# A decoder layer on eight cores: merge stage by two token groups with the output projection inside it, scores of the differential attention in pairs, loads ahead

## The chip, the cores and the metric

The program runs on all 8 cores of one Trainium2 chip. Each core works on two of the 16 sequences, with no exchange between cores. The metric is device time in microseconds of the slowest core. TensorE (PE) multiplies, VectorE (DVE), ScalarE (ACT) and GpSimd (POOL) do the rest, SyncE (SP) only issues transfers.

## What is computed

One decoder layer with two token mixers beside each other, a gated merge, an output projection, LayerNorm, a SwiGLU feed-forward and a second LayerNorm. Cut to what the change touches:

```python
y_a = native_sparse_attention(x)     # compressed + selected + window, gated, (B, S, 512)
# mixer B, differential attention: two softmax maps of one head, head dim 64
s = einsum('bqhcd,bkhcd->bhcqk', q, k) * 64 ** -0.5        # c = 0, 1
p = softmax(where(k_pos <= t, s, NEG))
o = einsum('bhqk,bkhe->bqhe', p[:, :, 0] - lam * p[:, :, 1], v)   # v: 128 wide
y_b = rms_norm(o) * norm_g * (1 - lambda_init)
# merge and output
gm = sigmoid(g_merge).reshape(B, S, 2, D)
merged = gm[:, :, 0] * (y_a @ w_branch_a) + gm[:, :, 1] * (y_b @ w_branch_b)
h = layer_norm(alpha * x + merged @ w_o)
g, u = split(h @ w_gate_up)
out = layer_norm(alpha * h + (silu(g) * u) @ w_down)
```

D is 1024, S is 2048, the feed-forward is 2816 wide. Matmuls are in bf16 with sums in float32.

## The kernel before

Every core runs the same stages for sequence 0 and then for sequence 1. Each engine's program is written out by hand, in order. What one engine needs of another is a wait on a semaphore, so an engine stands still at its first unmet wait and everything behind it in its program stands too. The order of the work is set by lists that all engines walk through (`nsa_steps`, `diff_steps`, `FF_HEAD`, `FF_AFTER`).

**Projections** (`pe_np`, L664 on) and then the **sparse attention** (`pe_na`, `nsa_steps` at L226). The sparse attention has 248 steps per sequence. In each, PE makes up to 1024 columns of scores (L877), ACT takes their exponentials (L977), POOL masks some of them (L1003 to L1011), and three steps later PE multiplies them with the values (L898, L901). DVE closes a head (L1047 to L1103). Between these, `fill` puts pieces of the projections that the differential attention needs: 56 tiles of eight 512-column matmuls (L941 for the first 16 tiles, which use the value weights `wdv`, L949 for the rest), two or three matmuls per step. ACT copies each finished tile out of PSUM (L1170). The first filling stands in step 8, and POOL loads `wdv` as its first action in this stage (L985), after the barrier between the stages.

**Differential attention** (`pe_da` L1182, `act_da` L1264). It has 144 steps per sequence, from `diff_steps` (L341). A step scores one block of keys (or up to two masked ones) for both maps of a head: two matmuls of 64 rows and up to 512 columns (L1194), into one of two pairs of PSUM banks, `2 * (n % 2)`. ACT takes one exponential over both (L1273). PE's order in step n is the scores of n, then the values of step n - 3 (L1210, eight matmuls of 128 rows and 129 columns), and around them a slot: every three steps hold either a merge gate (eight 512-column matmuls, L1224, in pieces of 3, 3 and 2; ACT makes a tanh of it, L1282) or a turn (four transposes, L1238) of a head's finished output. A turn waits for DVE's last operation on that output (`ydb`, L1368), and stands at the first slot that comes 10 or more steps after the head's last. Gates and turns share PSUM bank 7, so each waits until ACT has emptied it.

**Merge** (`pe_mg` L1382). 16 iterations, each with two 1024-deep gate projections of 512 tokens (L577), and four branch products (L1405, L1413) for two 128-channel pieces of the merged rows `MT`. The channel pair is the outer loop and the token group of 512 the inner: `i, tg = p // 4, p % 4`. ACT makes two sigmoids (L1428, L1430), DVE six operations (L1447 to L1453), with two buffers each for the products `mt0` and `mt1`.

**Output projection** (`pe_wo` L1506). Only after the whole merge do 16 tiles of 128 tokens follow. Each tile is 16 matmuls (L1530), and then goes through a chain over four engines: DVE adds the residual (L1569) and takes the statistics (L1476 to L1479), ACT subtracts the mean (L1484), POOL multiplies with the gain (L1497), DVE scales and shifts (L1503), ACT casts to bf16 (L1550, `hbf`), PE transposes (L1513), ACT copies into `h1T` (L1556). PE does the transposes of tile tt - 3 behind the matmuls of tile tt. Behind tiles 8, 9, 12, 13, 16 and 17 of this count it puts a feed-forward tile (L1614, L1619: gate and up, eight 512-column matmuls each; ACT's silu L1659, DVE's product L1683). A feed-forward tile needs the four transposed tiles of its token group. The order of the first twelve is `FF_HEAD`.

**Feed-forward** (`pe_ff`, from L1621). Two halves of 44 gate-up tiles and a down projection. Weights `wgub` come in three buffers; POOL loads the fourth piece after the last tile that reads the first one (L1596), which is tile 9 of the first half; tile 12 is its first reader.

## Time and profile before

| | us |
|---|---|
| median of 3 runs | 2789.86 |
| the 3 runs | 2670.80, 2789.86, 3036.67 |
| the profiled execution, its own time | 2671.68 |
| its span on the slowest core | 2670.2 |
| spans of the eight cores | 2654.4 to 2670.2 |

The span runs from the first to the last instruction on the slowest core, here core 1; 1.5 us of the execution's time lie around it. In rows of the timeline a group of matmuls is given by its start and a duration that runs to the modelled end of its last one, which overlaps the next group: for how long PE is held, the distance of two starts counts. "PEclk" is the mean granted clock of TensorE, where 1.00 is 2.4 GHz and half of it is 1.2 GHz.

### The profile page before, as it was taken

The page shows a single profiled execution, that of the slowest core. Times are in us where ns is not written, and L with a number is a line of the kernel's source. Part 1 is how long each engine was busy: PE and PEld are TensorE (multiplying, and loading weights), DVE is VectorE, ACT ScalarE, POOL GpSimd, SP SyncE. Part 2 cuts the span into 40 slices and gives each one's busy share as a digit, 9 for nine tenths or more (in the row PEclk, how much of TensorE's full clock was granted, in tenths as well). Part 3 has the DMA queues.
Part 4 walks back from the last instruction along what each step waited for, and adds up shares of the span by engine and source line. Part 5 has one row for each costly group of instructions (what it writes and reads, how often), then busy time and mean ns, then how long its engine had stood idle before and what let it go on. Part 6 is the DMA issues. An engine that isn't in the chain of part 4 may idle for free.

```text
span 2670.2 us, 50086 instructions; the slowest of 8 cores (2654.4 to 2670.2 us)
## 1 busy us (share of the span) xinstructions
PE 2436.6 (91%) x16544; PEld 1228.2 (46%) x16544; DVE 1214.6 (45%) x2616; ACT 1235.0 (46%) x1994; POOL 797.0 (30%) x1427
## 2 busy tenths in 40 slices
PE   4979899889998899999979888999999989999998
PEld 2455455444444444444435444544444444444443
DVE  3755652344557312211685565524435662122137
ACT  2358879777315310011524787987772252101112
POOL 1133443333107400010741444433330262000118
PEclk9989999999999999999989899999999999999999
DMA  9620121601304352051664201224013316311502
GB/s 186 80 29 2 17 24 15 88 10 13 76 9 95 69 70 32 8 76 24 169 144 55 29 6 19 26 36 63 9 13 79 64 34 89 40 16 16 83 16 119
DMA packets 177479, 136.93 MB, mean 51 GB/s; under 512 B 89168, under 2 KB 162000, under 8 KB 176720
## 3 DMA queue, kind: packets, MB, share of 16 engines
q0 software_dynamic: 158736, 70.14, 22.5%
q1 hardware_dynamic: 18496, 63.59, 7.6%
q8 instruction: 144, 2.36, 0.4%
q14 instruction: 103, 0.84, 0.1%
HBM read 183.38 MB, written 16.78 MB: 75 GB/s over the span
## 4 chain that ended last, share of the span: by engine, by line
PE 76%; DVE 11%; issue 5%; ACT 4%; DMA 2%; POOL 1%; DVEq 1%; POOLq 0%; ACTq 0%; SPq 0%
PE ps L1645 11%; PE ps L1614 11%; PE ps L1619 11%; PE ps L577 8%; PE ps L877 6%; PE ps L1210 4%; PE ps L949 4%; PE ps L1224 4%; PE ps L901 3%; PE ps L1530 3%; PE ps L1194 2%; PE ps L1405 2%; PE ps L1413 2%; PE ps L941 2%; DMA xf<-x 1%
## 5 line engine op out<-in xcount | busy, mean ns | idle before, releaser
L977 ACT ACTIVATE PT<-ps 128x512 bf16<-128x512 f32 (+1 forms) x912 | 476.9, 601 | 113.9 <-PE ps L877 107.5
L1659 ACT ACTIVATE sgt<-ps 128x512 bf16<-128x512 f32 x176 | 105.1, 597 | 625.9 <-PE ps L1614 625.9
L1683 DVE TENSOR_TENSOR AT<-ps,sgt 128x512 bf16<-128x512 f32 x176 | 121.8, 692 | 504.1 <-PE ps L1619 473.6
L1614 PE MATMUL ps<-h1T,wgub 128*128 128x512 bf16 x1408 | 337.7, 383 | 5.8 <-DMA wgub<-wgu 5.8
L1619 PE MATMUL ps<-h1T,wgub 128*128 128x512 bf16 x1408 | 334.1, 380 | 0.0
L1273 ACT ACTIVATE DT<-ps 128x1024 bf16<-128x1024 f32 (+1 forms) x288 | 276.5, 979 | 99.4 <-PE ps L1194 98.0
L1645 PE MATMUL ps<-WDN,AT 128*128 128x512 bf16 x1408 | 306.8, 379 | 0.0
L1596 POOL DMA_DIRECT2D wgub<-wgu x44 | 38.8, 882 | 713.2 <-PE ps L1619 572.5
L1007 POOL TENSOR_SCALAR_AFFINE_SELECT PT<-PT 128x128 bf16<-128x128 bf16 x512 | 148.8, 314 | 319.0 <-ACT PT L977 318.7
L1614 PEld LDWEIGHTS ps<-h1T,wgub 128*128 128x128 bf16 x1408 | 138.1, 99 | 172.1 <-issue 11.5
L1619 PEld LDWEIGHTS ps<-h1T,wgub 128*128 128x128 bf16 x1408 | 138.4, 98 | 168.4 <-issue 4.0
L1645 PEld LDWEIGHTS ps<-WDN,AT 128*128 128x128 bf16 x1408 | 137.2, 98 | 162.8
L877 PE MATMUL ps<-Tq,KE 96*128 96x512 bf16 (+3 forms) x640 | 188.3, 357 | 8.8 <-ACT PT L977 3.6
L949 PE MATMUL ps<-xT,dwbuf 128*128 128x512 bf16 x640 | 191.7, 385 | 0.0
L1210 PE MATMUL ps<-VD,DT 128*128 128x129 bf16 x2176 | 179.6, 223 | 8.4 <-DVE ac L1339 5.4
L901 PEld LDWEIGHTS ps<-VSW,PT 128*128 128x128 bf16 x3296 | 153.0, 99 | 70.4 <-issue 22.4
L901 PE MATMUL ps<-VSW,PT 128*128 128x65 bf16 x3296 | 175.0, 195 | 10.9 <-POOL PT L1007 5.8
L1210 PEld LDWEIGHTS ps<-VD,DT 128*128 128x128 bf16 x2176 | 134.5, 99 | 73.2 <-issue 51.3
L577 PE MATMUL ps<-xT,wbuf 128*128 128x512 bf16 x640 | 144.3, 386 | 21.5 <-SPq L570 11.1
L1224 PE MATMUL ps<-xT,mwbuf 128*128 128x512 bf16 x512 | 146.1, 388 | 8.7 <-ACT gth L1282 8.6
L1339 DVE COPY ac<-ps 128x387 f32<-128x387 f32 (+1 forms) x96 | 43.6, 509 | 178.1 <-PE ps L1210 177.1
L1530 PE MATMUL ps<-WO,MT 128*128 128x512 bf16 x512 | 119.8, 391 | 0.0
(193 smaller groups left out, 3411.7 us busy)
## 6 DMA issues: line engine op xcount, KB each, us to landing
wgub<-wgu POOLq DMA_DIRECT2D x44, 512.0 KB, 5.5
xf<-x SPq DMA_DIRECT2D x32, 512.0 KB, 4.9
z2acc<-x SPq DMA_DIRECT2D x32, 512.0 KB, 7.0
out<-z2acc SPq DMA_DIRECT2D x32, 512.0 KB, 2.7
WDN<-wdn POOLq DMA_DIRECT2D x44, 256.0 KB, 13.4
mwbuf<-wgm POOLq DMA_DIRECT2D x32, 256.0 KB, 4.9
wbuf<-wn POOLq DMA_DIRECT2D x20, 256.0 KB, 8.7
dwbuf<-wd POOLq DMA_DIRECT2D x20, 256.0 KB, 5.1
```

The lines of the kernel that those rows point to most:

```text
L577: mm = pe.matmul(pb(bank)[0:width, :], lhsT=w[:, k, :], rhs=xT[:, k, tg * 512:(tg + 1) * 512], start=k == 0, stop=k == 7)
L877: mm = pe.matmul(pb(bank)[:, off % 512:off % 512 + c1 - c0], lhsT=left, rhs=right, start=True, stop=True)
L901: mm = pe.matmul(pb(acc)[:, 65 * qb:65 * qb + 65], lhsT=p_, rhs=VSW[:, kb, v0 + g, 0:65], start=opens and c == c0, stop=closes and c + 128 ...
L949: mm = pe.matmul(pb(fill_bank(m)), lhsT=dwbuf[i][:, k, :], rhs=xT[:, k, tg * 512:(tg + 1) * 512], start=k == 0, stop=k == 7)
L977: act.activation(out=PT[n % NPT][:, 512 * i:512 * i + w], in_=pb(bank)[:, 0:w], func=AF.Exp, scale=0.125).then_inc(*tick("nexp", (s, n, i)))
L1210: mm = pe.matmul(pb(4 + i // 3)[:, i % 3 * 129:i % 3 * 129 + 129], lhsT=DT[n % NDT][:, p0:p0 + 128], rhs=VD[:, kb, st["H"], 0:129], start= ...
L1224: mm = pe.matmul(pb(7), lhsT=mwbuf[t % 4][:, k, :], rhs=xT[:, k, tg * 512:(tg + 1) * 512], start=k == 0, stop=k == 7)
L1273: act.activation(out=DT[n % NDT][:].rearrange("p (c q) -> p c q", c=2)[:, :, 0:w], in_=ps[:, b:b + 2, 0:w], func=AF.Exp, scale=0.125).then ...
L1530: mm = pe.matmul(pb(b + hf), lhsT=MT[:, kc, tt * 128:(tt + 1) * 128], rhs=WO[:, kc, hf * 512:(hf + 1) * 512], start=kc == 0, stop=kc == 7)
L1614: mm = pe.matmul(pb(b), lhsT=wgub[j % 3][:, k, 0:128], rhs=h1T[:, k, cs], start=k == 0, stop=k == 7)
L1619: mm = pe.matmul(pb(b + 1), lhsT=wgub[j % 3][:, k, 128:256], rhs=h1T[:, k, cs], start=k == 0, stop=k == 7)
L1645: mm = pe.matmul(pb(b + hf), lhsT=AT[:, jj, tt * 128:(tt + 1) * 128], rhs=WDN[:, jj, hf * 512:(hf + 1) * 512], start=jj == 0, stop=jj == 10)
```

## The change

1. The merge runs over pairs of token groups: first all channels for tokens 0 to 1023, then for 1024 to 2047 (`MERGE`). The gate weights of the merge are therefore loaded twice.
2. In iterations 8 to 15 of the merge PE also makes output tiles 0 to 7, in banks 6 and 7, and from iteration 10 on their transposes. ACT, DVE and POOL have the operations of the LayerNorm between those of the merge. `mt0` and `mt1` have one buffer each. The remaining 8 output tiles follow, with transposes of tile tt - 2 now, and a feed-forward tile behind each of tiles 9 to 15; two more stand behind the last transposes but one.
3. The first 8 feed-forward tiles use one pair of PSUM banks. One of the three `wgub` buffers is loaded during the merge, and the shift vector `lnb` as well; for this the tiles lie elsewhere in SBUF.
4. In the differential attention PE makes the scores of two steps in a row, and turns come 13 instead of 10 steps after the head's last.
5. In the sparse attention the filling begins in step 0, with four matmuls per step for the first three tiles; its first 16 tiles end at step 57 instead of 71, and the others start at step 76 instead of 74. `wdv` is loaded in the stage before.

```diff
 def nsa_steps(s):
+    def pieces(m):
+        if m < 3:
+            return (4, 4)
+        if m < 16:
+            return (2, 2, 2, 2)
+        return (2, 1, 2, 1, 2) if m < 24 else (3, 3, 2) if m % 2 else (2, 2, 2, 2)
-    n = 8
+    n = 0
...
-            n = 74
+            n = 76
...
-FF_HEAD = [(0, 0), (1, 0), (0, 1), (1, 1), (0, 2), (1, 2), (2, 0), (2, 1), (2, 2), (0, 3), (1, 3), (2, 3)]
-FF_AFTER = [8, 9, 12, 13, 16, 17]
+FF_HEAD = [(0, 0), (0, 1), (1, 0), (1, 1), (2, 0), (2, 1), (0, 2), (1, 2), (2, 2), (0, 3), (1, 3), (2, 3)]
+FF_AFTER = [9, 10, 11, 12, 13, 14, 15]
+MERGE = [(i, tg) for pair in range(2) for i in range(4) for tg in (2 * pair, 2 * pair + 1)]
...
-            if todo and n >= todo[0][1] + 10:
+            if todo and n >= todo[0][1] + 13:
...
 def pe_da(s):
+            if n < len(steps) and n % 2 == 0:
+                scores(n)
+                scores(n + 1)
             if n < len(steps):
-                scores(n)
...
 def pe_mg(s, turn):
-        for p in range(16):
-            i, tg = p // 4, p % 4
+        for p, (i, tg) in enumerate(MERGE):
...
+            if p >= 10:
+                pe_wo_turn(s, p - 10)
             for n, m, b in ((ready, i, 4), (full, i + 4, 2)):
...
+            if p >= 8:
+                pe_wo_tile(s, p - 8)
 def act_mg(s):
+            if p >= 10:
+                act_wo_cast(s, p - 10)
             act.wait_ge(*at("gm0", (s, n)))
...
+            if p >= 10:
+                act_wo_keep(s, p - 10)
+            if p >= 9:
+                ln_centre(z(p - 9), mv[(p - 9) % 4], (s, "wo", p - 9))
+        ln_centre(z(7), mv[3], (s, "wo", 7))
 def dve_mg(s):
+            if i and p >= 9:
...
+                ln_shift(z(p - 9), rstd[(p - 9) % 4], lnb, (s, "wo", p - 9))
+            if i and p >= 8:
+                dve_wo_tile(s, p - 8)
 def pool_mg(s):
+            if p == 2:
+                ff_weights(s, 0)
+            if p >= 8:
...
+                ln_root(mv[(p - 8) % 4], rstd[(p - 8) % 4], (s, "wo", p - 8))
+                ln_gain(z(p - 8), lng, (s, "wo", p - 8))
 def pe_wo(s):
+        for tt in range(8, NTT):
+            pe_wo_tile(s, tt)
+            pe_wo_turn(s, tt - 2)
             if tt in FF_AFTER:
                 pe_ff_tile(s, 0, FF_AFTER.index(tt))
+        pe_wo_turn(s, 14)
+        pe_ff_tile(s, 0, 7)
+        pe_ff_tile(s, 0, 8)
+        pe_wo_turn(s, 15)
 def act_wo(s):
+        for tt in range(8, NTT):
+            act_wo_cast(s, tt - 2)
+            act_wo_keep(s, tt - 2)
             if tt in FF_AFTER:
                 act_ff_tile(s, 0, FF_AFTER.index(tt))
+            ln_centre(z(tt), mv[tt % 4], (s, "wo", tt))
```

PE in the middle of the differential attention, before: `ps<-QD,KD` are scores (x2 is one step), `ps<-VD,DT` values, `ps<-xT,mwbuf` a merge gate.

```order
L1210 MATMUL ps<-VD,DT_156 128x129 x8
L1224 MATMUL ps<-xT,mwbuf_196 128x512 x3
L1194 MATMUL ps<-QD,KD 128x512 x2
L1210 MATMUL ps<-VD,DT_157 128x129 x8
L1224 MATMUL ps<-xT,mwbuf_196 128x512 x3
L1194 MATMUL ps<-QD,KD 128x512 x2
L1224 MATMUL ps<-xT,mwbuf_196 128x512 x2
L1210 MATMUL ps<-VD,DT_158 128x129 x8
L1194 MATMUL ps<-QD,KD 128x512 x2
```

PE in the middle of the differential attention, changed (L1210 are now the scores, L1226 the values, L1240 the gate).

```order
L1226 MATMUL ps<-VD,DT_161 128x129 x8
L1226 MATMUL ps<-VD,DT_156 128x129 x8
L1240 MATMUL ps<-xT,mwbuf_192 128x512 x3
L1210 MATMUL ps<-QD,KD 128x512 x4
L1226 MATMUL ps<-VD,DT_157 128x129 x8
L1240 MATMUL ps<-xT,mwbuf_192 128x512 x5
L1226 MATMUL ps<-VD,DT_158 128x129 x8
L1210 MATMUL ps<-QD,KD 128x512 x4
L1226 MATMUL ps<-VD,DT_159 128x129 x8
```

The scores of two steps stand together, and the values and gate pieces of two steps follow them.

PE in one of the last merge iterations and at the start of the output projection, before (`ps<-YA,WA` and `ps<-YB,WB` are branch products, `ps<-WO,MT` output tiles, `ps<-ident,hbf` transposes).

```order
L1405 MATMUL ps<-YA,WA 128x512 x4
L1413 MATMUL ps<-YB,WB 128x512 x4
L1530 MATMUL ps<-WO,MT 128x512 x64
L1513 MATMUL ps<-ident,hbf_212 128x128 x8
L1530 MATMUL ps<-WO,MT 128x512 x16
L1513 MATMUL ps<-ident,hbf_213 128x128 x8
```

PE in one of the last merge iterations, changed.

```order
L593 MATMUL ps<-xT,mwbuf_193 128x512 x8
L593 MATMUL ps<-xT,mwbuf_194 128x512 x8
L1590 MATMUL ps<-ident,hbf_210 128x128 x8
L1424 MATMUL ps<-YA,WA 128x512 x4
L1432 MATMUL ps<-YB,WB 128x512 x4
L1424 MATMUL ps<-YA,WA 128x512 x4
L1432 MATMUL ps<-YB,WB 128x512 x4
L1573 MATMUL ps<-WO,MT 128x512 x16
```

Four output tiles stood in a row before the first transposes; now an iteration of the merge lies between two tiles.

ACT at the start of the output projection, before: `z2acc<-z2acc,mv` is the centring, `hbf<-z2acc` the cast, `h1T<-ps` the copy after the transposes, `sgt` a silu.

```order
L1484 ACTIVATE z2acc<-z2acc,mv_204 128x1024
L1550 CAST hbf_213<-z2acc 128x1024
L1556 COPY h1T<-ps 128x8x128
L1484 ACTIVATE z2acc<-z2acc,mv_205 128x1024
L1550 CAST hbf_212<-z2acc 128x1024
L1556 COPY h1T<-ps 128x8x128
```

ACT in the last merge iteration and the first tiles behind it, changed (`sg` are the sigmoids).

```order
L1609 CAST hbf_211<-z2acc 128x1024
L1451 ACTIVATE sg_184<-ps 128x512
L1453 ACTIVATE sg_186<-ps 128x512
L1613 COPY h1T<-ps 128x8x128
L1529 ACTIVATE z2acc<-z2acc,mv_203 128x1024
L1529 ACTIVATE z2acc<-z2acc,mv_204 128x1024
L1609 CAST hbf_210<-z2acc 128x1024
L1613 COPY h1T<-ps 128x8x128
L1529 ACTIVATE z2acc<-z2acc,mv_201 128x1024
L1609 CAST hbf_211<-z2acc 128x1024
```

The centring of tile 7 stands ahead of the cast of tile 6, at the one place where two centrings follow each other; after it each tile's cast comes before the next centring.

## Rows read from the trace of the kernel before

**Rows 1.** The page's second part: granted clock of TensorE in 40 slices

```profile
PEclk9989999999999999999989899999999999999999
```

**Rows 2.** Stretches: length; PE, PEld, DVE, ACT, POOL busy (x instructions); PEclk, DMA share, GB/s

```profile
475.80:688.20 212.40, 191.28 (x1724) 102.43 (x1724) 87.75 (x240) 159.94 (x191) 77.85 (x140) 0.97 0.29 36
688.20:800.50 112.30, 110.88 (x518) 50.27 (x517) 67.19 (x110) 20.97 (x34) 4.93 (x7) 1.00 0.22 48
800.50:927.50 127.00, 109.30 (x577) 51.53 (x575) 73.48 (x96) 57.77 (x61) 70.75 (x57) 0.96 0.37 78
...
2113.00:2241.00 128.00, 110.75 (x577) 51.98 (x575) 73.42 (x96) 57.76 (x61) 70.12 (x56) 0.95 0.29 64
```

**Rows 3.** Waits of PE in the output projection, 800.5 to 928

```profile
PE ps L1513 <- ACT hbf L1550: 14.5, 8, 3.6
PE ps L1614 <- DMA wgub<-wgu: 3.2, 1, 3.2
```

**Rows 4.** Timeline of PE there: start, us, instructions, idle before and releaser

```profile
879.46 3.62 PE L1530 MATMUL ps<-WO,MT 128*128 128x512 bf16 x16
882.91 0.61 PE L1513 MATMUL ps<-ident,hbf 128*128 128x128 bf16 x8
883.36 3.62 PE L1530 MATMUL ps<-WO,MT 128*128 128x512 bf16 x16
```

**Rows 5.** One tile's operations on DVE, ACT and POOL there

```profile
807.72 1.22 DVE L1569 SCALAR_TENSOR_TENSOR z2acc<-z2acc,ps 128x1024 f32<-128x1024 f32 x1 [0.52 <-PE ps L1530]
...
810.74 1.15 ACT L1484 ACTIVATE z2acc<-z2acc,mv 128x1024 f32<-128x1024 f32 x1 [2.30 <-DVE mv L1479]
...
812.03 2.35 POOL L1497 TENSOR_TENSOR z2acc<-z2acc,lng 128x1024 f32<-128x1024 f32 x1 [0.17 <-ACT z2acc L1484]
...
828.35 1.28 DVE L1503 SCALAR_TENSOR_TENSOR z2acc<-z2acc,rstd,lnb 128x1024 f32<-128x1024 f32 x1 [0.32 <-POOL z2acc L1497]
...
829.78 1.04 ACT L1550 CAST hbf<-z2acc 128x1024 bf16<-128x1024 f32 x1 [0.51 <-DVE z2acc L1503]
```

**Rows 6.** Identity and sigmoid on ACT in the projection stage, 138 us

```profile
138.11 0.19 ACT L738 ACTIVATE GT<-ps 128x24 f32<-128x24 f32 x1
138.20 0.47 ACT L728 ACTIVATE xh<-ps,hb 128x254 f32<-128x254 f32 x1
```

**Rows 7.** Timeline of PE in the differential attention

```profile
571.40 0.39 PE L1194 MATMUL ps<-QD,KD 64*128 64x512 bf16 x2
571.73 0.63 PE L1210 MATMUL ps<-VD,DT 128*128 128x129 bf16 x8
572.19 0.81 PE L1224 MATMUL ps<-xT,mwbuf 128*128 128x512 bf16 x3
...
573.70 0.62 PE L1210 MATMUL ps<-VD,DT 128*128 128x129 bf16 x8
574.25 0.39 PE L1194 MATMUL ps<-QD,KD 64*128 64x512 bf16 x2
...
579.31 0.39 PE L1194 MATMUL ps<-QD,KD 64*128 64x384 bf16 x4
579.63 0.63 PE L1210 MATMUL ps<-VD,DT 128*128 128x129 bf16 x8
```

**Rows 8.** Waits of PE in the differential attention of sequence 1, 1790 to 2001

```profile
PE ps L1238 <- DVE ydb L1368: 7.0, 4, 2.3
```

**Rows 9.** Exponentials of three steps on ACT, differential attention

```profile
576.56 2.86 ACT L1273 ACTIVATE DT<-ps 128x1024 bf16<-128x1024 f32 x3
```

**Rows 10.** PE at the start of the sparse attention

```profile
158.27 0.48 PE L898 MATMUL ps<-VC,PT 128*128 128x97 bf16 x4 [1.46 <-POOL PT L1003]
158.56 1.05 PE L877 MATMUL ps<-Tq,KW 96*128 96x512 bf16 x3
160.53 0.49 PE L898 MATMUL ps<-VC,PT 128*128 128x97 bf16 x4 [0.92 <-DVE ysum L1055]
```

**Rows 11.** The same columns in the sparse attention, 222 to 246

```profile
222.00:246.00 24.00, 23.43 (x250) 13.19 (x247) 12.88 (x52) 22.75 (x46) 10.32 (x34) 1.00 0.01 2
```

More of the change, by code:

```diff
@@ L288, in nsa_steps @@
         if m == 16:
-            n = 74
+            n = 76
         k = 0
-        for piece in ((2, 2, 2, 2), (2, 1, 2, 1, 2), (3, 3, 2))[0 if m < 16 else 1 if m < 24 else 2 * (m % 2)]:
+        for piece in pieces(m):
             out[n]["fill"] = (m, k, k + piece)
@@ L1471, in sp_mg @@
         sp.wait_ge(*at("dy", (s, 15)))
+        sp.dma_start(out=lnb[:], in_=D["ln1_b"]).then_inc(*land("lnb", s))
         for tt in range(8):
@@ new lines, in turn_bank, with pe_wo_turn @@
+    def turn_bank(t_):
+        return 6 if t_ < 6 else 6 + t_ % 2
+    def pe_wo_turn(s, t_):
+        pe.wait_ge(*at("hbf", (s, t_)))
+        if t_ <= 7:
+            pe.wait_ge(*at("zt", (s, min(t_ + 1, 7))))
+        if t_ == 6:
+            pe.wait_ge(*at("h1T", (s, 5)))
+        if t_ >= 8:
+            pe.wait_ge(*at("h1T", (s, t_ - 2)))
+        for k in range(8):
+            mm = pe.transpose(out=pbf(turn_bank(t_))[:, k * 128:(k + 1) * 128], in_=hbf[t_ % 2][:, k * 128:(k + 1) * 128],
+                              identity=ident[:])
+        mm.then_inc(*tick("hpose", (s, t_)))
@@ L1615, in pe_ff_tile @@
         mm.then_inc(*tick("ffg", (s, half, m)))
-        if before >= 0 and not (half == 0 and m in (5, 6)):
+        if before >= 0 and not (half == 0 and m in (8, 9)):
             pe.wait_ge(*at("AT", (s, half, before)))
@@ L1630, in pe_ff @@
         for half in range(2):
-            for m in range(0 if half else len(FF_AFTER) + 1, 44):
+            for m in range(0 if half else FF_DONE, 44):
                 pe_ff_tile(s, half, m)
@@ L1662, in act_ff @@
         for half in range(2):
-            for m in range(0 if half else len(FF_AFTER) + 1, 44):
+            for m in range(0 if half else FF_DONE, 44):
                 act_ff_tile(s, half, m)
@@ L1687, in dve_ff @@
         for half in range(2):
-            for m in range(0 if half else len(FF_AFTER), 44):
+            for m in range(0 if half else FF_DONE, 44):
                 dve_ff_tile(s, half, m)
```

186 lines of the change are left out of this document (94 added, 92 removed).

## The prediction

> **What bounds the kernel.** I read the page first, then the stretches, then PE's waits and its timeline where it waits. TensorE's granted clock is at full level (2.4 GHz) in most slices [rows 1]. In the stretches PE is the busiest engine: 191.28 of 212.40 us in the differential attention, 110.88 of 112.30 in the merge, 109.30 of 127.00 in the output projection [rows 2]. So each us that PE stands still counts, and each us that PE is held counts, as long as no other engine is close behind. The output projection is the worst stretch: PE idles 127.00 - 109.30 = 17.7 us, and a mean clock of 0.96 over 127 us costs about 0.04 x 127 = 5.1 us more. That is 22.8 us in sequence 0, and by the same sum 17.25 + 6.4 = 23.6 us in sequence 1 [rows 2]. 14.5 us of the idle time are waits for `hbf`, 3.2 for `wgub` [rows 3].
>
> **Merge and output projection.** The matmuls stay the same: 16 iterations, 16 output tiles, transposes, feed-forward tiles. Moved is what lies between. An output tile holds PE for 882.91 - 879.46 = 3.45 us [rows 4]; a merge iteration for 6.9 us (16 in 112.30) [rows 2], and transposes take 0.45 us (882.91 to 883.36) [rows 4]. A new iteration is thus 6.9 + 3.45 + 0.45 = 10.8 us.
>
> The chain behind an output tile is 1.22 for the sum, about 1.7 for the statistics (the gap to the centring's release, 0.21 us aggregation with it), 1.15 centring, 2.35 gain, 1.28 shift, 1.04 cast [rows 5], with five hand-overs of some 0.1 us: some 9.2 us. In the new merge the transposes of a tile stand 10.8 + 3.45 = 14.3 us after its matmuls, so 5 us of slack. Queues: DVE has 67.19 / 16 = 4.2 us of merge operations per iteration [rows 2], 0.2 more for the waits that one buffer in place of two brings, and 1.22 + 1.7 + 1.28 of the tile: 8.6 of 10.8 us. POOL has 2.35 + 1 of it, ACT 20.97 / 16 = 1.3 for the sigmoids, 1.15 + 1.04, and the copy, as long as the cast: 4.5. I go through iteration p from its start: DVE's sum of tile p - 9 at 0.1, statistics to 3.0, ACT's copy behind the transposes 4.1 to 5.1, centring to 6.25, gain to 8.7, while DVE's merge runs to 9.4; then shift to 10.7, cast at the head of the next iteration, needed 2.4 us later. Nothing of PE waits. The merge itself has almost no idle time to lose (1.4 us of 112.30).
>
> Behind the merge I find four places where PE still waits. (a) ACT's centring of tile 7 stands ahead of the cast of tile 6. Tile 7 ends 3.45 us behind the last branch product; sum and statistics take it to 6.5, centring to 7.7, cast to 8.7; PE reaches the transposes at 6.9: 1.9 us. (b) The transposes of tile 14 stand one feed-forward tile after output tile 15: DVE's sum, statistics and shift end 4.3 us after it, cast 5.4, PE is there at 3.9: 1.6. (c) Feed-forward tile 9 stands directly behind the last transposes and needs ACT's copy, which I put at the cast's 1.04 [rows 5] with hand-overs: 1.2. (d) The wait for `wgub` stays, since `FF_HEAD` still has tile 9 as the last reader of the first piece and tile 12 as the next one's first: 3.2 [rows 3], and 1.5 for the clock behind it. Sum 9.4 us, against 22.8 and 23.6. Gain 13.4 + 14.2 = 27.6; I take 27. Bounds: nothing waits, 46; the transposes wait as they do now but for the first four, 10.
>
> Transfers: 8 more gate pieces, and `wgub`, are issued by POOL, behind a gain of a tile at worst, two iterations (21.6 us) ahead of their reader. SP's loads of residual tiles 8 to 15 were released one by one and are now released together behind the last product with `WB`; the first must land within 7 us. Each is 0.5 MB. I take nothing for them; if the first is 3 us late, DVE is late once, 2 us per sequence, which the 10 holds.
>
> A rule speaks against this stage. ACT now alternates sigmoid with centring (an identity with bias). In the trace both alternate in the projection stage 0.09 us apart, with no table load between [rows 6]. The Trainium skill, ScalarE: Activation LUTs, section What ACT_TABLE_LOAD costs, puts a switch between table sets at 2.66 us; were these two sets, ACT would need 2 x 2.66 more in each iteration, 9.8 of 10.8 us. The row decides: one set.
>
> **Differential attention.** Scores use 64 rows, everything else 128. Two 512-column scores run beside each other on the two halves of the rows: from start to the next start it is 571.73 - 571.40 = 0.33 us; four (384, 384, 128, 128 columns) take 579.63 - 579.31 = 0.32. One 512-column matmul takes 0.216 (16 in 3.45), so the pair is 0.22 and the change of form 0.11. Values hold PE 0.46 before a gate piece (571.73 to 572.19) but 0.55 before scores (573.70 to 574.25), so the change back costs 0.1 [rows 7]. Two steps' scores in a row save one change each way, 0.2 us per pair; 72 pairs x 0.2 = 14.4 us per sequence at most.
>
> How much counts depends on ACT. Three exponentials in a row take 2.86 us, 0.95 each [rows 9]; a tanh or a copy of half the width adds, as an estimate from that, 0.5 every three steps: 3.35. A slot with a gate holds PE 3 x (0.33 + 0.56) + 8 x 0.216 = 4.4 us now, 4.1 then: above ACT, so 32 such slots bring 9.6 us. A slot with a turn holds PE 2.9 now, 2.6 then: ACT bounds it, saving nothing. What goes there is the wait for `ydb`, 7.0 us per sequence [rows 8], since turns come 3 steps (some 4 us) later than before and the longest such wait is 2.3. I count 6. Against it: PE starts the second scores of a pair only when the exponential before last is out. With scores at 0, the second exponential ends at 2.45, or 3.0 with a tanh between, and PE is at these scores at 2.7 + 0.2. So 0.1 to 0.2 us in each pair with a tanh, and some lag in turn slots: 2 us. Net 9.6 + 6 - 2 = 13.6, I take 14 per sequence, 28. Bounds: 4 (pairing cancelled by waits, half of `ydb`) to 21 (14.4 + 7) per sequence.
>
> **Sparse attention.** In steps 58 to 71 PE had 0.43 us of filling per step, and ACT a copy for every fourth. In 222 to 246, mostly such steps, PE is busy 23.43 and ACT 22.75 of 24 us [rows 11]: taking 6 us off PE lets ACT bound, and that has 1.3 us of slack in 24 plus 4 copies of 0.47 less: about 2 us. In the first eight steps the filling falls into gaps of PE. There the clock is at 1.2 GHz: three matmuls of 512, 384 and 128 columns take 1.05 us [rows 10]. Filling costs 0.86 us per step at 2.4 GHz, 1.73 at 1.2. A step there takes about 2 us (158.27 to 160.53 [rows 10]), bound by DVE's head closing (`ysum`), so it fits at the higher level and barely not at the lower. With PE busy through those gaps I expect the higher level for longer, worth 1.5 us. Sum 3.5, twice 7. Bounds: -2 (cold filling in the way) to 6 per sequence.
>
> **Sum.** 27 + 28 + 7 = 62. From the execution's own 2671.68 (span 2670.2 and 1.5 around it): 2609.7, I say 2610. The median of the three runs, 2789.86, lies 118 us above that execution, the lowest run, 2670.80, beside it. The forecast is for that lowest level.
>
> **Rivals.** (1) The waits move instead of going: engines in the merged stage hold each other up. The four-engine chain has 5 us of slack on paper, DVE 2.2. If each of the six transposes in the merge waited 2 us, that is 24 in both sequences: 2634. For: DVE and ACT both serve two chains in order. Against: no step in my walk is later than PE. (2) Pairing yields nothing: two bank pairs are both taken at a pair's start, and ACT falls idle or late. Then 22 of the 28 go: 2632. For: ACT is busy 159.94 of 212.40 [rows 2] and its work comes in bursts. Against: 2.7 us of PE per pair against 2.45. (3) Slower: the same place, but each pair waits for one whole exponential, 0.95 x 72 x 2 = 137 us; with 34 from the other parts, 29 for the changes of form and 14 for `ydb` saved: 2671.7 - 77 + 137 = 2732. It decides once PE's work between pairs is below two exponentials with tanh and hand-over, 3.0; mine is 2.7 to 2.9, so it bites at the edge only. (4) More goes than I count: the clock stays up and (a) to (d) shrink: 2590. (5) The clock falls as PE gets denser: if the merge and the output projection, 2 x 220 us of PE [rows 2], ran at the 0.8 that the lowest slice of the middle shows [rows 1], 440 x 0.25 = 110 us more: 2720. The densest stretch here, the merge with 110.88 of 112.30 us busy, has clock 1.00 while all eight cores run it [rows 2]. The Trainium skill, TensorE: Matmul & The Clock Gate, section Seeing it yourself, says that a die with three or more cores in dense matmuls is held to 13/16 of the clock, which would make of the 440 us 102 more. The trace disagrees: that merge is not slowed.
>
> **Numbers.** Forecast 0.62, (1) 0.12, (2) 0.14, (3) 0.02, (4) 0.08, (5) 0.02. Range 2582 to 2645. 2% is 53.4 us, about what a measurement of this kernel can tell from no change: 2618.2. The forecast lies 8 us beyond it, so some 0.53 of its 0.62 is faster, with (4) and a little of (1) and (2): 0.62. Same 0.34, slower 0.04.
>
> **What would show it.** Output tiles inside the merge without a wait of PE for `hbf`; about 10 us of idle time and clock between the last branch product and feed-forward tile 12, with (a) 1.9 and (d) 3.2 to be seen; differential attention near 198 us instead of 212, no waits for `ydb`, four score matmuls in 0.55 us; sparse attention 3 us shorter. Wrong: new waits of PE for exponentials above 3 us per sequence, waits for `hbf` inside the merge, or a clock near 0.8 in dense stretches.

## The result, and the profile after

The changed kernel took 2651.64 us in its profiled execution and 2697.59 us in the median of five runs (2650.72 to 2945.94); the kernel before, on the same chip, took 2673.99 (2669.74 to 3036.67). Some executions are longer, with a lower mean granted clock on the cores of one die or of both (down to 0.81); the ratios leave them out, and of `e3_cast`, profiled in such an execution, only the undisturbed cores 4 to 7 are read. The ratio of the changed kernel is 0.9924, with a 95% interval of 0.9895 to 0.9953: faster by 0.8%, within 2%. The forecast was 2610, with a range of 2582 to 2645; the gain was 20 us in place of 62.

The first thing to read is a table by stage. Each stage runs from its first matmul to the next stage's first (first score of the sparse attention, first score of the differential attention, first product with `WA`, first down product), in us, median of the eight cores; 0 and 1 are the sequences. The middle stage holds the merge, the output projection and the first half of the feed-forward up to its down product.

```
                  ahead  sparse0 diff.0 merge+0  rest0  sparse1 diff.1 merge+1  tail   slowest core
before            153.2   322.4  215.6   344.6   425.5   322.5  215.2   345.1   317.0   2670.2
after             154.8   325.5  207.5   338.6   425.4   326.6  206.3   337.3   317.0   2650.2
forecast, change            -3.5   -14    -13.5             -3.5   -14    -13.5
measured, change   +1.6    +3.1   -8.1    -6.0    -0.1    +4.1   -8.9    -7.8     0
```

No part came out as forecast: merge and output gave 13.8 us of 27, the differential attention 17.0 of 28, and the sparse attention cost 7.2 where a gain of 7 was forecast, which is the largest miss. (Medians of stages do not add up exactly to the median span.) On core 1, the slowest, merge+ went only from 348.2 to 343.3 and from 349.3 to 345.5.

**Merge and output.** Three stretches of core 1, sequence 0, then two of sequence 1: the first eight merge iterations, the iterations with tiles inside (sequence 0 alone), and what is behind. Columns as in [rows 2].

```profile
686.80:748.00 61.20, 56.73 (x252) 24.78 (x251) 34.43 (x53) 9.91 (x17) 9.24 (x11) 0.94 0.67 120
748.00:828.00 80.00, 80.00 (x408) 37.69 (x407) 67.16 (x80) 27.97 (x35) 23.56 (x25) 1.00 0.15 15
828.00:935.00 107.00, 98.44 (x492) 46.15 (x491) 51.88 (x66) 41.12 (x46) 50.89 (x45) 0.95 0.50 102
1987.90:2050.00 62.10, 53.15 (x238) 23.49 (x237) 31.82 (x49) 9.97 (x17) 9.23 (x11) 0.92 0.58 112
2133.00:2240.00 107.00, 97.38 (x501) 45.63 (x500) 51.94 (x67) 41.84 (x47) 51.06 (x45) 0.98 0.47 92
```

The second row is the walk of the prediction, and it holds: PE is busy for 80.00 of 80.00 us. The old merge was a stretch without idle time to speak of (110.88 of 112.30 in [rows 2]); its first half now has 4.5 us of it and 9.0 in sequence 1. The waits of PE, 686 to 1030, then of sequence 1, 1987 to 2334 (us in all, times, longest):

```profile
PE ps L1590 <- ACT hbf L1609: 5.7, 2, 3.6
PE ps L593 <- DMA mwbuf<-wgm: 3.1, 2, 2.0
PE ps L1684 <- ACT h1T L1613: 1.5, 1, 1.5
PE ps L1684 <- DMA wgub<-wgu: 1.3, 1, 1.3
...
PE ps L593 <- DMA mwbuf<-wgm: 7.5, 1, 7.5
PE ps L1590 <- ACT hbf L1609: 5.8, 2, 4.0
```

The 14.5 us for `hbf` of [rows 3] are 5.7 now, in two places, (a) and (b) of the prediction. (A wait of 1.4 us for `ydb` in each sequence was there before as well.) New is the wait for `mwbuf`, the gate pieces. The DMA issues of 686 to 735 (count, size each, median us from issue to landing) show it:

```profile
z2acc<-x SPq DMA_DIRECT2D x8, 512.0 KB, 13.4
mwbuf<-wgm POOLq DMA_DIRECT2D x6, 256.0 KB, 14.3
wgub<-wgu POOLq DMA_DIRECT2D x1, 512.0 KB, 24.1
```

The median of six hides the two pieces that PE waits for. They are issued at 694.46 and 696.38, just behind the start of SP's loads at 693.10. Their time to landing, in sequence 0 and in sequence 1 (us, least, median, most), and PE at the first of them:

```profile
DMA to landing us min/median/max: 20.2/21.3/22.3
DMA to landing us min/median/max: 25.2/25.5/25.7
...
714.95 2.92 PE L593 MATMUL ps<-xT,mwbuf 128*128 128x512 bf16 x8 [2.04 <-DMA mwbuf<-wgm]
```

And place (a), in two timelines: PE, and DVE ahead of it with POOL's gain of that time (start, us, then [idle before <- who ended it]).

```profile
839.35 1.01 PE L1590 MATMUL ps<-ident,hbf 128*128 128x128 bf16 x8 [3.63 <-ACT hbf L1609]
840.15 6.19 PE L1573 MATMUL ps<-WO,MT 128*128 128x512 bf16 x16
```

```profile
827.98 2.61 DVE L1481 TENSOR_TENSOR MT<-mt,mt 128x512 bf16<-128x512 f32 x1
...
832.09 0.69 DVE L1481 TENSOR_TENSOR MT<-mt,mt 128x512 bf16<-128x512 f32 x1
...
827.70 2.35 POOL L1542 TENSOR_TENSOR z2acc<-z2acc,lng 128x1024 f32<-128x1024 f32 x1 [0.59 <-ACT z2acc L1529]
```

The wait is 3.63 us, not 1.9, and the tile behind it takes 6.19 us for 16 matmuls that take 3.62 in [rows 4]: 2.6 us more at the lower clock. The same sum of two gated products takes 0.69 us at 832.09, and 2.61 at 827.98, while POOL's gain runs. Inside the merge PE does not wait for this, but little is left. In the last merge iteration ACT's cast and PE's transposes of the same tile stand as follows:

```profile
823.32 1.05 ACT L1609 CAST hbf<-z2acc 128x1024 bf16<-128x1024 f32 x1 [6.57 <-DVE z2acc L1548]
...
824.75 0.61 PE L1590 MATMUL ps<-ident,hbf 128*128 128x128 bf16 x8
```

The cast is out 0.4 us before the transposes begin; the prediction's walk had 2.4.

**Sparse attention.** Counting exponentials from the stage's first and lining up both traces, core 1 of sequence 0 is 4.4 us ahead of before at exponential 156 and 3.9 behind at 228; little changes after that. The stretch from exponential 120 to 228, columns as in [rows 2], first of before, then of after:

```profile
247.00:317.00 70.00, 59.52 (x629) 33.42 (x628) 42.44 (x101) 58.79 (x118) 28.11 (x70) 0.95 0.18 17
```

```profile
246.20:320.70 74.50, 62.74 (x625) 34.97 (x624) 41.79 (x101) 58.27 (x116) 26.70 (x69) 0.90 0.15 15
```

As many matmuls keep PE busy 3.2 us longer, at a mean granted clock of 0.90 in place of 0.95, and idle time grows by 1.3. PE's waits for DVE's closings in this stretch, before, then after:

```profile
PE ps L898 <- DVE r L1036: 2.7, 2, 1.6
PE ps L901 <- DVE ytmp L1101: 1.9, 1, 1.9
PE ps L898 <- DVE ysum L1055: 1.1, 1, 1.1
...
PE ps L946 <- DVE ybf L1119: 4.8, 2, 2.7
PE ps L915 <- DVE ysum L1071: 2.8, 2, 2.2
```

Four waits of up to 1.9 us, 5.7 in all, have become four of up to 2.7, 7.6 in all. The loss lies where the rotary tiles run. In 222 to 246, the stretch that had 1.3 us of ACT slack in [rows 11], now:

```profile
222.00:246.00 24.00, 20.37 (x224) 11.92 (x222) 13.47 (x52) 20.68 (x42) 11.39 (x36) 0.97 0.01 2
```

**Differential attention.** The waits of PE in sequence 0, 479.1 to 686.6:

```profile
PE ps L1226 <- DVE ac L1357: 7.4, 6, 1.9
PE ps L1210 <- ACT DT L1291: 5.5, 13, 0.6
```

The wait for `ydb` of [rows 8] is gone from this stage. In its place the scores wait for exponentials (5.5 us in 13 waits) and the values for `ac`. The unit of the saving is right: four 512-column scores in a row take 0.54 us (575.97 to 576.51) where two pairs took 2 x 0.33 [rows 7], and values ahead of a gate 0.45 where they took 0.55 ahead of scores.

### The profile page after: what moved, and what is told of

Its sections match the earlier page's. It is cut to its first block, busy times and chain, and to the rows that moved or that the text cites. A ratio compares the mean times of both kernels' runs of the same rounds, so it can differ in the third digit from the quotient of the medians.

```text
span 2650.2 us, 50152 instructions; the slowest of 8 cores (2625.1 to 2650.2 us)
## 1 busy us (share of the span) xinstructions
PE 2416.2 (91%) x16544; PEld 1229.4 (46%) x16544; DVE 1241.0 (47%) x2616; ACT 1228.8 (46%) x1994; POOL 800.2 (30%) x1443
## 4 chain that ended last, share of the span: by engine, by line
PE 74%; DVE 9%; issue 5%; ACT 5%; DMA 4%; POOL 2%; DVEq 0%; POOLq 0%; ACTq 0%; SPq 0%
PE ps L1715 11%; PE ps L1684 11%; PE ps L1689 11%; PE ps L593 7%; PE ps L894 6%; PE ps L966 4%; PE ps L1573 4%; PE ps L918 3%; PE ps L1240 3%; PE ps L1226 3%; ACT DT L1291 2%; PE ps L1210 2%; DMA mwbuf<-wgm 2%; PE ps L958 2%; PE ps L1424 2%
## 5 line engine op out<-in xcount | busy, mean ns | idle before, releaser
L1291 ACT ACTIVATE DT<-ps 128x1024 bf16<-128x1024 f32 (+1 forms) x288 | 269.1, 978 | 96.7 <-PE ps L1210 95.8
L1226 PE MATMUL ps<-VD,DT 128*128 128x129 bf16 x2176 | 169.9, 222 | 17.6 <-DVE ac L1357 14.7
L1226 PEld LDWEIGHTS ps<-VD,DT 128*128 128x128 bf16 x2176 | 134.6, 98 | 78.5 <-issue 51.7
L593 PE MATMUL ps<-xT,wbuf 128*128 128x512 bf16 x640 | 144.9, 388 | 20.6 <-SPq L586 10.8
L1240 PE MATMUL ps<-xT,mwbuf 128*128 128x512 bf16 x512 | 139.2, 386 | 8.6 <-ACT gth L1300 7.8
L593 PE MATMUL ps<-xT,mwbuf 128*128 128x512 bf16 x512 | 120.9, 391 | 10.6 <-DMA mwbuf<-wgm 10.6
```

The lines of the kernel that those rows point to most:

```text
L593: mm = pe.matmul(pb(bank)[0:width, :], lhsT=w[:, k, :], rhs=xT[:, k, tg * 512:(tg + 1) * 512], start=k == 0, stop=k == 7)
L1226: mm = pe.matmul(pb(4 + i // 3)[:, i % 3 * 129:i % 3 * 129 + 129], lhsT=DT[n % NDT][:, p0:p0 + 128], rhs=VD[:, kb, st["H"], 0:129], start= ...
L1240: mm = pe.matmul(pb(7), lhsT=mwbuf[t % 4][:, k, :], rhs=xT[:, k, tg * 512:(tg + 1) * 512], start=k == 0, stop=k == 7)
L1291: act.activation(out=DT[n % NDT][:].rearrange("p (c q) -> p c q", c=2)[:, :, 0:w], in_=ps[:, b:b + 2, 0:w], func=AF.Exp, scale=0.125).then ...
```

## The experiments

The ratios are to the kernel before, in the same job; stages are read as above. Where no ratio stands, one execution's stages are read. Kernels that do the same in a stage differ there by up to 3 us from run to run.

**1. Where the sparse attention lost.**

```diff
-            n = 76
+            n = 74
```

> The changed kernel with the rotary tiles of the sparse attention starting at step 74 again, instead of 76; the early start of the fill stays. Theory: the sparse attention runs 4.5 us ahead of before until exponential 158 and then loses 8 us, because the rotary tiles, two steps later, meet the closings of the heads on DVE. Then sparse attention is 317 to 321 us per sequence (325.3 and 326.7 in the changed kernel, 322.0 and 323.5 before), the whole time falls by 8 to 16 us against the changed kernel, to some 2640. Rival: the loss comes from the early fill itself, which leaves steps 58 to 71 empty, or from something else; then it stays within 1 us of 325 and 327.

Measured: 2641.27 us, ratio 0.9871 (0.9842 to 0.9899), sparse attention 321.7 and 322.1. The shift of the rotary tiles by two steps cost 3.8 and 4.5 us. The exponentials 120 to 228 of core 1:

```profile
247.60:316.60 69.00, 58.69 (x625) 32.87 (x624) 42.68 (x101) 58.01 (x116) 28.36 (x69) 0.96 0.17 17
```

The clock is back at 0.96, PE 4 us less busy. But the size was off: 317 to 321 was expected, since I took the lead of 4.4 us at exponential 156 for a gain. Most of it was work put off. Against before, the early filling gives 0.7 and 0.4 us in the median core; on core 3, sequence 0, it is 1.1 us in the first 12 exponentials and 1.3 at the stage's end.

**2. The gate pieces.** SP's loads start in iteration 4, two tiles per iteration, the first `wgub` piece in iteration 6.

```diff
-            if p == 2:
+            if p == 6:
                 ff_weights(s, 0)
...
+        sp.wait_ge(*at("gm1", (s, 9)))
         sp.dma_start(out=lnb[:], in_=D["ln1_b"]).then_inc(*land("lnb", s))
         for tt in range(8):
+            if tt and tt % 2 == 0:
+                sp.wait_ge(*at("gm1", (s, 9 + tt)))
             z_load(s, tt)
```

> The changed kernel with SP's loads of lnb and of the residual tiles 0 to 7 held back to iteration 4 of the merge and then let go two by two, and POOL's load of the first wgub piece at iteration 6 instead of 2. Theory: the gate pieces land late (14.3 and 17.2 us) since they share the DMA engines with 4 MB of residual tiles and 0.5 MB of wgub. Then the waits for mwbuf (3.1 us in sequence 0, 7.5 in sequence 1) fall below 1 us each, the clock stays up behind them, and the merge stage is 5 us shorter in sequence 0 and 9 us in sequence 1: 2637 in all. Rival 1: the pieces are late for their own number or for other cores' traffic; then the waits stay above 2 and 5 us. Rival 2: the wait moves to the residual tiles, which DVE needs from iteration 8 on: PE then waits inside the merge for zt, as long as it gained.

Measured: 2634.86 us, ratio 0.9856 (0.9820 to 0.9893); merge+ 333.6 and 334.6, with the slowest cores at 335.1 and 336.4 in place of 343.3 and 345.5. On core 1 no wait for `mwbuf` is left in either sequence. The first four pieces, issued before SP's loads begin, and all six of 684 to 731:

```profile
DMA to landing us min/median/max: 4.0/4.6/4.9
...
mwbuf<-wgm POOLq DMA_DIRECT2D x6, 256.0 KB, 4.8
```

The two pieces that took 20.2 and 22.3 us take 4.0 and 4.6: the 4 MB of residual tiles (and `wgub`) beside them made them late. The sixth piece, now issued beside such loads, takes 13.0, but its reader comes later. Rival 2 fails too: PE waits for none of the tiles. The Trainium skill, DMA: Bandwidth & Descriptors, section Queues, rings and completion order, says that each DMA engine takes turns between the queues it has work for, packet by packet. These rows agree: a small transfer of one queue is slowed by large ones of another.

**3. The cast ahead of the centring.** ACT's centring of tile 7 goes behind the cast of tile 6.

> The changed kernel with ACT's centring of output tile 7 behind its cast of tile 6 instead of ahead of it. Theory: PE's wait of 3.6 us (sequence 0) and 4.0 us (sequence 1) in front of the transposes of tile 6 is the centring, which waits for DVE's statistics of tile 7. Then that wait falls to 1 us or less, and with it goes the half clock behind it (2.6 and 1.7 us): the whole is 8 to 11 us shorter than the changed kernel, some 2641. Rival: the cast of tile 6 waits for DVE's shift anyway, since DVE is late by the slow sum of the last gated product (2.6 us in place of 0.7); then the wait falls by less than 1 us each.

Measured: ratio 0.9896 (0.9866 to 0.9925), merge+ 339.0 and 340.1: nothing gained. PE on core 5:

```profile
830.37 0.61 PE L1589 MATMUL ps<-ident,hbf 128*128 128x128 bf16 x8
830.81 3.62 PE L1572 MATMUL ps<-WO,MT 128*128 128x512 bf16 x16
838.27 1.01 PE L1589 MATMUL ps<-ident,hbf 128*128 128x128 bf16 x8 [3.84 <-ACT hbf L1608]
```

Both the theory and the rival miss: the wait at tile 6 went, and one of 3.84 us came at tile 7. PE has 3.45 + 0.45 + 3.45 = 7.35 us of work between tile 7 and its transposes, and the chain takes 7.35 + 3.84 = 11.2. So the order on ACT only decided where the wait shows; what remains is too little work of PE between a tile and its transposes, once no merge iteration lies between. Experiment 5 tests this.

**4. Pairs and turns apart.** Scores are issued step by step again, turns at 13 steps kept.

```diff
-            if n < len(steps) and n % 2 == 0:
-                scores(n)
-                scores(n + 1)
             if n < len(steps):
+                scores(n)
```

> The changed kernel with the scores of the differential attention issued step by step again, not in pairs; the turns stay 13 steps behind. It separates the pairing from the turns. Theory: the pairing saves changes of the matmul's form (0.2 us per pair), but part of it is lost to waits of the scores for the exponentials before last (11.6 us in both sequences against 2.0 before); then without it a differential attention takes 209 to 213 us, 3 to 6 more than the changed kernel's 207.7 and 205.9, and most of that stage's gain is the pairing's; the turns have 3 to 6 of it. Rival: the pairing yields nothing, all of the 8 to 9 us are the later turns (ydb); then this stage stays at 206 to 208 us.

Measured: ratio 0.9916 (0.9888 to 0.9944); the stage takes 209.9 and 210.0. The later turns had 5.7 and 5.2 us, as forecast (6); the pairs only 2.4 and 3.7 of a forecast 7.6, so the expectation that most of the gain is the pairs' missed. In the other kernels with pairs and late turns the stage takes up to 208.3 and 208.1, so the pairs' worth is uncertain by 1 to 2 us. The reverse, pairs with turns at 10 steps (`f4_turn10_72` below), took 213.8 and 214.5, above the 212 to 213 expected: the pairs alone give 1.8 and 0.7. The two parts do not add up independently, since with pairs the later turns give 6.3 and 8.2.

**5. The order behind the merge.** With `e1_rot74` and `e2_loads` in it:

```diff
-FF_AFTER = [9, 10, 11, 12, 13, 14, 15]
+FF_AFTER = [8, 10, 11, 12, 13, 14, 15]
...
-            pe_wo_turn(s, tt - 2)
             if tt in FF_AFTER:
                 pe_ff_tile(s, 0, FF_AFTER.index(tt))
-        pe_wo_turn(s, 14)
+            pe_wo_turn(s, tt - 2)
         pe_ff_tile(s, 0, 7)
+        pe_wo_turn(s, 14)
         pe_ff_tile(s, 0, 8)
```

ACT and DVE follow in the same order.

> The changed kernel with three things together: rotary tiles from step 74, the later loads of e2_loads, and a new order behind the merge: the first feed-forward tile stands ahead of the transposes of tile 6 (none in the next iteration), each later one ahead of the transposes of its iteration, also that of tile 14; ACT's centring of tile 7 stands behind the cast of tile 6. Holding that centring back alone moved PE's wait of 3.6 us from the transposes of tile 6 to those of tile 7 (3.8 us), since PE is there 7.4 us behind output tile 7 and the chain of sum, statistics, centring, gain, shift and cast takes 11.2. Theory: with 10.8 us of PE work in between both waits go, and that of tile 14 (2.1 us) too; with the clock behind them some 8 us per sequence: merge, output and first half of the feed-forward fall from 333.6 and 334.6 (e2_loads, medians of the cores) to 325 to 328. Sparse attention as in e1_rot74, 322. The whole: 2612 to 2620. Rival: DVE, with sum, statistics, shift and product, 4.9 us of 7.4, is the bound there; then the waits move on to tiles 8 to 10 and the stage stays above 330.

Measured: 2620.24 us, ratio 0.9818 (0.9798 to 0.9837); merge+ 326.4 and 326.6, as expected. The stretch from tile 7's sum on, and the wait for `hbf` of core 1 in 684 to 1012:

```profile
817.00:900.00 83.00, 80.27 (x431) 38.47 (x429) 50.13 (x65) 39.41 (x44) 42.56 (x34) 1.00 0.40 102
```

```profile
PE ps L1592 <- ACT hbf L1611: 0.4, 1, 0.4
```

Of 5.7 us for `hbf` 0.4 is left and the clock stays at 1.00. DVE was not the bound.

**6. Gain and exponentials cut.** In one kernel POOL's gain covers one column for tiles 0 to 7, and exponentials half their width from step 30 on; in the next one exponentials are cut alike, scores go one by one, and the filling is that of before, with the rotary tiles from step 74. Both leave out a part of the computation.

```diff
+            w = w if n < 30 else w // 2
             act.activation(out=DT[n % NDT][:].rearrange("p (c q) -> p c q", c=2)[:, :, 0:w], ...
```

> The changed kernel with two parts of the computation left out: POOL's product with the gain for output tiles 0 to 7 is made for one column instead of 1024, and from step 30 of the differential attention on each exponential covers half its width. (A) Theory: DVE's sum of the gated products takes 2.61 us instead of 0.69 in each merge iteration in which POOL's gain runs beside it; without the gain all take 0.69 and PE's wait ahead of the transposes of tile 6 falls from 3.6 to 1.7 or less. Rival: the sum is slow for another reason (its operands, ACT beside it): then it stays at 2.6. (B) Theory: behind the first head, ACT bounds the differential attention in bursts (turns, tanh), which is where the 0.2 us per pair go; with half the exponentials ACT has slack, and against the same kernel without pairs (f3) the steps 36 to 143 are 6 to 10 us shorter. Rival: DVE's closing of a row group (the wait of the next group's values for ac) bounds them; then the distance between paired and unpaired stays below 3 us.

> The changed kernel with the scores of the differential attention one by one, half the width of each exponential left out from step 30 on (as f2), and the filling of the sparse attention as before (start at step 8, value weights loaded at that stage's start). (B) see f2: the counterpart without pairs. (C) Theory: the early start of the filling is worth 1 us in a sequence at most and its earlier load of the value weights costs 1.6 us ahead of the sparse attention in sequence 0 (154.8 against 153.2); then this kernel has sparse attention 322.4 and 322.5 and 153.2 ahead of it, as before, and early filling is worth nothing. Rival: the 1.6 us are chance or another part of the change; then they stay.

(A) The sum on DVE, and PE ahead of the transposes of tile 6, on core 1 without the gain:

```profile
816.39 0.69 DVE L1482 TENSOR_TENSOR MT<-mt,mt 128x512 bf16<-128x512 f32 x1
...
826.24 0.61 PE L1593 MATMUL ps<-ident,hbf 128*128 128x128 bf16 x8 [2.12 <-ACT hbf L1612]
826.68 3.62 PE L1576 MATMUL ps<-WO,MT 128*128 128x512 bf16 x16
```

2.61 us became 0.69, in all such iterations. The wait of 3.63 us became 2.12, more than the 1.7 expected, and the clock didn't fall behind it. Tile 6's own gain, cut as well, is not what its cast had waited for: in the changed kernel that tile's shift ends at 833.98, and the cast begins at 837.96, behind the centring of tile 7. The forecast's 1.9 for (a) was near the truth for a DVE without POOL beside it. The Trainium skill, SBUF — State Buffer, section Who interferes with whom, says that a VectorE instruction with two inputs in SBUF contends with a GpSimd instruction that reads SBUF, and that the pair of ports they share is locked for the whole of the one that comes first. The changed kernel's trace agrees; the first of the seven such places of sequence 0, beside the last one, shown above:

```profile
762.35 0.69 DVE L1479 TENSOR_TENSOR mt<-ps,KD 128x512 f32<-128x512 f32 x1
763.14 2.14 DVE L1481 TENSOR_TENSOR MT<-mt,mt 128x512 bf16<-128x512 f32 x1
...
762.39 2.35 POOL L1542 TENSOR_TENSOR z2acc<-z2acc,lng 128x1024 f32<-128x1024 f32 x1 [1.16 <-ACT z2acc L1529]
```

This sum starts 0.75 us into a gain and takes 2.14, the last one 0.28 us into one and takes 2.61; both end 0.54 us behind the gain's end (765.28 against 764.74, 830.59 against 830.05), wherever they started. One in sequence 1, at 2111.39, starts with its gain and takes 2.89. The product at 762.35, with one input in PSUM, takes its 0.69 us beside the gain.

(B) Whole stages, with half the exponentials: 196.7 and 195.8 paired, 204.9 and 204.9 one by one. The pairs are worth 8.2 and 9.1 us here, against 2.4 and 3.7 with whole exponentials. By steps, lining up the exponentials on core 1: from step 36 to 143 the pairs gain 7.8 and 7.5 us here, 0.0 and 2.3 with whole ones (against core 4 of `e4_unpaired`). PE's wait for ACT's `DT` falls from 5.5 to 0.9, that for `ac` stays:

```profile
PE ps L1226 <- DVE ac L1358: 7.6, 6, 1.7
PE ps L1210 <- ACT DT L1292: 0.9, 2, 0.5
```

The stage on core 1, sequence 0, columns as in [rows 2]: whole exponentials one by one (`e4_unpaired`) and in pairs (the changed kernel), then half exponentials one by one and in pairs:

```profile
482.60:692.50 209.90, 191.33 (x1741) 102.08 (x1742) 90.74 (x251) 160.64 (x193) 77.71 (x140) 0.99 0.28 37
479.10:686.80 207.70, 184.42 (x1741) 104.73 (x1742) 91.49 (x251) 158.42 (x193) 77.57 (x140) 0.97 0.30 37
478.50:683.70 205.20, 191.19 (x1740) 101.91 (x1741) 91.14 (x251) 120.92 (x193) 78.75 (x140) 0.99 0.30 37
480.10:675.50 195.40, 178.80 (x1741) 101.69 (x1742) 92.87 (x251) 115.84 (x193) 79.56 (x140) 0.99 0.31 39
```

With half the exponentials the pairs take 12.4 us off PE's busy time and add 2.6 idle. With whole ones they take off 6.9 and add 4.7, and the clock goes from 0.99 to 0.97, which over 208 us is an estimated 4 us (0.02 x 208). So the saving is eaten in two ways, by waits and by the lower clock. The waits for `ac` grow with the pairs in both cases (5.7 to 8.3 and 6.2 to 8.5 us over both lines of PE): they take a share, but do not tell the cases apart.

(C) With the filling and the value weights as before, sparse attention is 323.0 and 321.4, so the early start is worth nothing to be seen beside `e1_rot74` (321.7 and 322.1). Ahead of it stand 154.1 us, not 153.2: the value weights' earlier load is not shown to be what costs the 1.6 us there (the rival of C).

**7. The best place for the rotary tiles, and other attempts on ACT.**

> The changed kernel with the turns 10 steps behind again and the pairs kept, and the rotary tiles of the sparse attention from step 72. Theory: the later turns are worth 5.5 us per sequence (215.6 to 209.9 without pairs), so pairs with turns at 10 steps take 212 to 213. Rival: the two overlap, as pairs shift ACT's work; then 208 to 210. Rotary tiles: what costs 4 us between steps 76 and 74 is which closings of DVE they meet; two steps earlier is expected within 2 us of 321.7 and 322.1, since the pattern of closings repeats every few steps, with 74 as the best place. Rival: the earlier the better; then 318.

> f1_reorder with the rotary tiles of the sparse attention from step 72 instead of 74. From the stages of f1_reorder (322.0 and 322.0 in the sparse attention) and f4_turn10_72 (320.5 and 317.9 with step 72): 1.5 and 4.1 us less, so 2613 to 2617 in all. Rival: the place of the rotary tiles and the stages behind it interact; then it stays at 2620.

> g1_best with the rotary tiles from step 70. If earlier is simply better (76: 325.5 and 326.6; 74: 321.7 and 322.1; 72: 320.5 and 317.9), 318 and 315. If what counts is which closings of heads on DVE a tile meets, it is within 2 us of step 72 or worse.

> g1_best with the filling of the sparse attention at step 8 and the value weights loaded at the stage's start, as before the change; rotary tiles from step 72. Theory: the early filling gives 1 us per sequence in the stage's first 12 exponentials and nothing behind them, and costs 0.9 to 1.6 us ahead of the stage in sequence 0: so sparse attention 321 to 322 and 319, ahead of it 153.2 to 154, the whole within 2 us of g1_best. Rival: the room in steps 58 to 71 is needed when the rotary tiles come at 72; then sparse attention is 3 us or more longer than in g1_best.

> g1_best with the scaled copy behind each turn of the differential attention (YB, 0.68 us, 16 per sequence) made by DVE instead of ACT. Theory: ACT bounds that stage from step 36 on; half the exponentials less took 10.8 and 10.5 us off it. With 10 us less of copies on ACT, which stand in the turn slots where PE has least to do, the stage falls from 208.3 and 206.3 to 202 to 205. Rival: DVE's closings are in the same burst, and each copy delays the freeing of the accumulators (ac) or PE's turns; then the stage stays above 206 and PE's waits for ac grow from 7.4 us.

```
                      sparse0 sparse1  diff.0 diff.1  merge+0 merge+1
start 76 (after)       325.5   326.6
start 74 (e1)          321.7   322.1
start 74 (f1)          322.0   322.0    208.3  206.3   326.4   326.6
start 72 (f4)          320.5   317.9    213.8  214.5
start 72 (g1)          318.9   319.3    208.3  208.1   326.8   326.7
start 70 (g4)          321.4   321.6    207.8  206.8   326.5   326.6
start 72, fill at 8 (g3) 320.7 319.4    207.2  206.5   327.0   326.6
start 72, YB on DVE (g2) 320.2 319.9    222.1  220.2   326.6   327.3
```

Earlier is not simply better: 72 is the best of four places (74 had been expected), and 70 is as 74. That fits a loss by what a tile meets, not by when it starts. The kept traces show where PE waits over 1.5 us between exponentials 120 and 228, on cores 1 and 3 alike: from 76 for `ybf` at 159 (2.0) and at 204 (2.7), `ysum` at 174 (2.2) and POOL's mask at 222 (2.2); from 72 only for `ybf` at 159 (3.2) and `ysum` at 169 (1.6 to 2.3); from 74, as before the change, for `ytmp` at 144 (1.9), `r` at 180 (1.6) and the mask at 218 (1.8); from 70 for `r` at 164 (1.6), `ysum` at 174 (2.3) and `ybf` at 204 (2.2). The stretch of `g1_best`, beside those above:

```profile
248.20:315.60 67.40, 58.42 (x625) 32.90 (x624) 42.05 (x101) 58.23 (x116) 28.73 (x69) 0.96 0.18 18
```

No run moved one closing alone, so that these waits cause the loss is read from the traces and not tested.

`g1_best` took 2614.22 us (2610.45 to 2621.28), ratio 0.9781 (0.9753 to 0.9808), 2.2% faster than the kernel before (1.9 to 2.5), faster than the changed one, and within its expectation. `g3_oldfill72` has its slowest core at 2608.3 and its median core at 2605.7, beside 2613.2 and 2605.1 of `g1_best`: again nothing for the early filling, and 154.6 us (153.2 to 154 had been expected) ahead of the sparse attention although its value weights come late. `g2_yb_dve` is worse, as its rival said: ratio 0.9901 (0.9865 to 0.9936) and the stage 14 and 12 us longer. Relieving ACT does not help when the work goes to the engine that closes the row groups:

```profile
PE ps L1240 <- DVE YB L1396: 10.4, 4, 2.6
PE ps L1226 <- DVE ac L1355: 8.3, 6, 1.9
```

## Why the prediction was wrong, point by point

- **Merged iteration, 10.8 us without a wait of PE.** Right: 80.00 of 80.00 us busy, transposes 10.8 us apart. The margin was smaller than said, 0.4 us for 2.4, as DVE's sum takes 2.61 us beside POOL's gain, which no term of the walk had.
- **Gate pieces, "I take nothing for them".** This step failed. They were said to be issued 21.6 us ahead, two iterations with an output tile in each. The two late ones are issued in iteration 1 for iterations 4 and 5, and iterations 0 to 7 have no output tile in them: the first was out 18.4 us before PE came to it (694.46 to 712.91), and took 20.2 us to land. The lead is the smaller part, as 21.6 us would not have covered 22.3, nor the 25.7 of sequence 1. The larger one is the landing, 4.0 us without company: the prediction looked at the queue ahead of them on POOL and at SP's tiles 8 to 15, not at tiles 0 to 7, SP's 4 MB released just before them. It cost 5.0 us in sequence 0 and 2.7 in sequence 1 in the median core (`e2_loads`), and 9 and 11 on core 1, which the time counts.
- **(a), 1.9.** Mis-sized: 3.6 and 4.0, of which the blocked sum on DVE had 1.5 (`f2_nogain_halfexp`), and 2.6 us of clock behind it that the sum did not hold. (b) 2.1 for 1.6, (c) 1.5 for 1.2; (d) 1.3 and 2.5 for 3.2. The clock was counted behind (d) alone.
- **Rival 1, "the waits move".** It did not come inside the merge, where it was put; behind it `e3_cast` showed it in pure form.
- **Pairs, 9.6 - 2 = 7.6 per sequence.** The price per pair is right (0.2 us), the cover is not: 2.4 and 3.7 were left. The failed step is to hold 4.4 or 4.1 us of PE per slot against 3.35 of ACT as means. ACT's work comes in bursts, and what gate slots save is waited for where turns are near; with the waits the clock falls, which no term held. Lined up by steps against `e4_unpaired` (core 1 against its core 4), the pairs have gained 3.2 us in sequence 0 by step 48; then slots 48 and 51 are both turns, and at step 54 the gain is 1.4; it is 2.8 at step 84, slots 84 and 87 are turns, and 1.5 at step 90. With half the exponentials it is 3.5 at both 48 and 54, and 10.1 at the end. For the pairs alone, rival (2), that pairing yields nothing, is nearer than the forecast; its price is not, since it let 22 of the 28 us go, more than the pairs' 15, and 17 came.
- **`ydb`, 6.** Right: 5.7 and 5.2 without pairs (6.3 and 8.2 with them).
- **Sparse attention, 3.5 per sequence, bounds -2 to 6.** Wrong in sign, and outside the bounds: +3.1 and +4.1. Two steps failed. The start at 76 in place of 74 is in the diff and was given no term; it cost 3.8 and 4.5. And taking 6 us of filling off PE gave nothing, not 2: in 222 to 246 PE is busy 20.37 and ACT 20.68 of 24 us, where they were at 23.43 and 22.75 in [rows 11]. Neither took over; what bounds there is no busy share at all, as the loop waits on a chain over several engines (no run told which link). The clock part was right in kind: in the first 10 us of the stage PE's mean granted clock is 1.00, where it was 0.64. In size it was 1.1 us at exponential 12 for 1.5, and on core 1 it is down to 0.1 at exponential 60.
- **Clock, rival 5.** It did not come: 1.00 in the densest stretch, on all of PE's time there. The rule of the Trainium skill (TensorE: Matmul & The Clock Gate, Seeing it yourself) that a die with three or more cores in dense matmuls is held to 13/16 is again not borne out by this trace.
- **One table set.** Right: sigmoid and centring alternate in the merge, where ACT is busy 27.97 of 80 us; its table loads of 1.28 us stand at 685.3 and 848.6 us, none between.
- **Left open:** the 1.6 us ahead of the sparse attention, and, by a run of its own, that the waits for `ybf`, `ysum` and the mask are what the start at 76 costs.

## What to carry to other kernels

Add up what the other queues move while a small transfer is under way, and count its lead in the iterations that it really lies in. A saving on the busiest engine counts only in slots where that engine is the bound by itself: check it slot by slot, not by the mean. When one wait is to be removed, measure the whole chain against the work of the waiting engine before reordering: with 11.2 us of chain and 7.35 of work a wait only changes its place, and 3.45 us of other work put in between leaves 0.4 of it.
